# DeltaNet pairs: key-side exponentials first, query sides and due lower parts later

### What is the reference?

```python
gc = jnp.cumsum(to_chunks(g), axis=-1)
diff = gc[..., :, None] - gc[..., None, :]
decay = jnp.where(incl, jnp.exp(jnp.where(incl, diff, 0.0)), 0.0)
kb = kc * bc[..., None]
m = jnp.where(strict, jnp.einsum('nbhid,nbhjd->nbhij', kb, kc) * decay, 0.0)
t_inv = lax.linalg.triangular_solve(eye + m, jnp.broadcast_to(eye, m.shape), left_side=True, lower=True,
                                    unit_diagonal=True)
u = jnp.einsum('nbhij,nbhje->nbhie', t_inv, vc * bc[..., None])
w = jnp.einsum('nbhij,nbhjd->nbhid', t_inv, kb * jnp.exp(gc)[..., None])
qk = jnp.einsum('nbhid,nbhjd->nbhij', qc, kc) * decay

def step(state, inp):
    ...
    o_i = (jnp.einsum('bhcd,bhde->bhce', q_i * jnp.exp(g_i)[..., None], state)
           + jnp.einsum('bhij,bhje->bhie', qk_i, v_new))
```

### What was edited?

The bounds and exponentials are split into four parts, keys of both directions first and queries after; the query bounds are made behind the key sides, the products of the query sides behind the first mask (`D_U` times `lm`). The call of `lower_gates` at the spot head is taken out, so that what was due there is made by the call at turn, behind the sum with the identity. ACT takes the exponentials in four calls of half the width, and those for `D_QEG` still follow them.

```diff
--- before.py
+++ after.py
@@ -134,7 +134,7 @@
            a_sq=1, a_ss=1, a_rt=1, a_ok=1, tr_mm=6, tr_ev=6, v_rt=1, v_ok=1,
            at_s=12, at_m=12, at_e=24, at_t=12, at_pt=12, at_pv=12, at_n=24, at_o=3,
            b_mm=3, b_v=3, b_t=3, b_ev=3,
-           d_x=9, d_d0=6, d_e=12, d_m=6, d_mt=3, d_t1=3, d_ct=30, d_w=15, d_we=30,
+           d_x=9, d_d0=12, d_e=18, d_m=6, d_mt=3, d_t1=3, d_ct=30, d_w=15, d_we=30,
            d_tt=15, d_uu=15, d_u=30, d_t=30, d_uvk=6, d_uve=3, d_uwe=6, d_kd=6,
            s_ws=12, s_vn=6, s_z=6, s_st=6, s_o=6, s_or=6,
            oc_sq=2, oc_v=4, oc_mm=3, oc_ev=3, gsig=4,
@@ -1107,7 +1107,7 @@
                         link(nc.gpsimd.tensor_tensor(D_KW[d], ktok[:, t], bc(beg[:, t, h4], DK), ALU.mult))
                     for d in range(2):
                         t = TILE[pair][d]
-                        wait(pool, "d_e", layer, 4 * pair + 3 + d)
+                        wait(pool, "d_e", layer, 6 * pair + 5 + d)
                         nc.gpsimd.tensor_tensor(D_QEG[d], D_QEG[d], cv[:, 0:4, TCOL[t]:TCOL[t] + P], ALU.mult)
                     for s in range(1, LAST + 1):
                         for d in range(2):
@@ -2321,9 +2321,10 @@
 
                 for pair in range(3):
                     gates_of(pair, "head")
-                    for x in range(2):
-                        wait(act, "d_d0", layer, 2 * pair + x + 1)
-                        go(d_mq[x], d_mq[x], ACT.Exp).then_inc(S["d_e"], 1)
+                    for x in range(4):
+                        part = d_mq[x % 2][:, 256 * (x // 2):256 * (x // 2 + 1)]
+                        wait(act, "d_d0", layer, 4 * pair + x + 1)
+                        go(part, part, ACT.Exp).then_inc(S["d_e"], 1)
                     for d in range(2):
                         go(D_QEG[d], v3(B[2 + 3 * d][:, :], 4), ACT.Exp).then_inc(S["d_e"], 1)
                     gates_of(pair, "in")
@@ -2897,25 +2898,26 @@
                                                    bc(gcs[r, TILE[pair][d], 4 * d:4 * d + 4], CHUNK), ALU.subtract)
                     link(last)
                     for d in range(2):
-                        v.tensor_tensor(D_QK[d], D_VT[d], inclB[:, d].unsqueeze(1).to_broadcast([P, DNH, CHUNK]), ALU.min)
                         v.tensor_scalar(D_M[d], D_VT[d], -1.0, 0.0, ALU.mult, ALU.min).then_inc(S["d_d0"], 1)
-                    lower_gates(splits_by(pair, "head"))
                     wait(dve, "d_x", layer, 3 * pair + 3)
                     for x in range(2):
-                        wait(dve, "d_e", layer, 4 * pair + x + 1)
+                        wait(dve, "d_e", layer, 6 * pair + x + 1)
                         for h in range(DNH):
                             n = 4 * x + h
                             last = v.scalar_tensor_tensor(D_M[x][:, h], lane_bank(3, keys_of[x], 0)[:, h], beta[:, TILE[pair][x], n:n + 1], D_M[x][:, h],
                                                           ALU.mult, ALU.mult)
                         last.then_inc(S["d_m"], 1)
-                    for x in range(2):
-                        v.tensor_tensor(D_QK[x], lane_bank(3, keys_of[x], 1), D_QK[x], ALU.mult)
+                    for d in range(2):
+                        v.tensor_tensor(D_QK[d], D_VT[d], inclB[:, d].unsqueeze(1).to_broadcast([P, DNH, CHUNK]), ALU.min).then_inc(S["d_d0"], 1)
                     wait(dve, "d_m", layer, 2 * pair + 2)
                     eye = eyeP.unsqueeze(1).to_broadcast([P, DNH, CHUNK])
                     wait(dve, "d_mt", layer, pair + 1)
                     for d in range(2):
                         last = v.tensor_tensor(D_U[d], lane_bank(4, d), lm[:, 0, 1 - d].unsqueeze(1).to_broadcast([P, DNH, CHUNK]), ALU.mult)
                     link(last)
+                    for x in range(2):
+                        wait(dve, "d_e", layer, 6 * pair + 3 + x)
+                        v.tensor_tensor(D_QK[x], lane_bank(3, keys_of[x], 1), D_QK[x], ALU.mult)
                     for d in range(2):
                         last = v.tensor_tensor(D_U[d], D_U[d], eye, ALU.add)
                     last.then_inc(S["d_t1"], 1)
```

### What does the profiler show before the change?

One profiled execution on the slowest core, in us unless ns is written; L12 is line 12 of the kernel. 1 busy time (PEld: TensorE's weight loads), 2 busy tenths in 40 slices (PEclk: granted clock), 3 DMA queues, 4 the chain that ended last, 5 costly groups with the idle time before them and its releaser, 6 DMA issues.

```text
span 1753.5 us, 32485 instructions
## 1 busy us (share of the span) xinstructions
PE 1691.1 (96%) x14079; PEld 1438.7 (82%) x14079; DVE 1062.1 (61%) x1479; ACT 796.1 (45%) x1105; POOL 253.0 (14%) x220
## 2 busy tenths in 40 slices
PE   5999999999999999999999999999999999999997
PEld 3889788889988999887999688889978665567885
DVE  1877567558645343424967656657738644346887
ACT  2446742236344232225355733236446534335775
POOL 2620032132000000001620042230003000000001
PEclk9999999999999999999999999999999999999999
DMA  9562162214753434337551162216748999999994
GB/s 363 196 231 105 49 230 73 98 50 169 264 180 97 138 102 144 122 119 279 177 203 55 49 230 81 91 50 221 263 148 292 385 355 347 375 325 394 382 379 198
DMA packets 175401, 351.07 MB, mean 200 GB/s; under 512 B 5241, under 2 KB 60561, under 8 KB 174752
## 3 DMA queue, kind: packets, MB, share of 16 engines
q1 hardware_dynamic: 171024, 334.50, 53.3%
q0 software_dynamic: 4240, 14.56, 2.3%
HBM read 320.46 MB, written 28.58 MB: 199 GB/s over the span
## 4 chain that ended last, share of the span: by engine, by line
PE 78%; DMA 10%; DVE 4%; ACT 4%; issue 3%; SPq 1%; POOL 1%; DVEq 0%; POOLq 0%; ACTq 0%
PE bank L1267 6%; PE bank L1269 5%; PE bank L1268 5%; PE bank L1747 4%; PE bank L1749 4%; PE bank L1896 4%; PE bank L1748 3%; PE bank L1307 3%; PE bank L1309 3%; PE bank L1308 3%; PE bank L1865 3%; PE bank L1868 3%; PE bank L1866 3%; DMA ring<-in_moe_w_up 3%; PE bank L1180 2%
## 5 line engine op out<-in xcount | busy, mean ns | idle before, releaser
L2060 ACT ACTIVATE ring_split<-ring 128x1024 fp32r<-128x1024 f32 (+2 forms) x85 | 119.3, 1430 | 172.3 <-DMA ring<-in_ffn_w_up 100.4
L1269 PE MATMUL bank<-hT_hi,ring_split 128*128 128x384 f32 x576 | 194.4, 337 | 0.0
L3081 DVE TENSOR_TENSOR ring_split<-ring,ring_split 128x2048 fp32r<-128x2048 f32 (+1 forms) x27 | 71.7, 2685 | 140.8 <-ACT ring_split L2060 140.8
L1267 PE MATMUL bank<-hT_hi,ring_split 128*128 128x384 f32 x384 | 141.2, 368 | 0.0
L1309 PE MATMUL bank<-ring_split,hT_hi 128*128 128x256 f32 x480 | 135.2, 282 | 0.0
L1268 PE MATMUL bank<-hT_lo,ring_split 128*128 128x384 f32 x384 | 128.7, 335 | 0.0
L853 DVE TENSOR_TENSOR ring_split<-ring,w_upper_a 128x2048 fp32r<-128x2048 f32 (+2 forms) x54 | 96.5, 1814 | 51.9 <-PE bank L1896 32.1
L1747 PE MATMUL bank<-hT_hi,ring_split 128*128 128x384 f32 x352 | 120.0, 341 | 1.5 <-DVE hT_lo L3066 1.5
L1749 PE MATMUL bank<-hT_hi,ring_split 128*128 128x384 f32 x352 | 119.2, 339 | 0.0
L1748 PE MATMUL bank<-hT_lo,ring_split 128*128 128x384 f32 x352 | 117.8, 335 | 0.0
L1307 PE MATMUL bank<-w_gran,hT_hi 128*128 128x256 f32 x384 | 107.7, 280 | 1.3 <-ACT ktok L2060 1.3
(11 more groups left out here) (476 smaller groups left out, 4339.9 us busy)
## 6 DMA issues: line engine op xcount, KB each, us to landing
ring<-in_w_in SPq DMA_DIRECT2D x28, 2048.0 KB, 9.1
ring<-in_ada_w SPq DMA_DIRECT2D x24, 2048.0 KB, 11.4
ring<-in_moe_w_down SPq DMA_DIRECT2D x18, 1536.0 KB, 9.5
ring<-in_moe_w_gate SPq DMA_DIRECT2D x26, 1024.0 KB, 8.0
ring<-in_moe_w_up SPq DMA_DIRECT2D x26, 1024.0 KB, 10.9
ring<-in_w_branch SPq DMA_DIRECT2D x8, 1536.0 KB, 9.1
ring<-in_ffn_w_gate SPq DMA_DIRECT2D x11, 1024.0 KB, 5.4
ring<-in_ffn_w_up SPq DMA_DIRECT2D x11, 1024.0 KB, 7.9
```

Of the source, the lines that this page charges most:

```text
L1267: mm(out, hi, hT_hi[:, k], start=k == 0, stop=False)
L1269: last = mm(out, lo, hT_hi[:, k], start=False, stop=k == KT - 1)
L2060: return go(out, in_, ACT.Copy)
```

### How long did it take before?

| what | value |
|---|---|
| median of 3 runs | 1756.6 us (1751.78 to 1761.83) |
| the profiled execution's own time | 1755.32 us |
| its span in the trace | 1753.5 us |
| PE busy | 1691.1 us (96%) |
| DVE busy | 1062.1 us (61%) |
| ACT busy | 796.1 us (45%) |
| POOL busy | 253.0 us (14%) |
| the chain that ended last | PE 78%, DMA 10%, DVE 4%, ACT 4%, issue 3% |

### Faster or slower?

The kernel now needs 0.98% more time.

The changed kernel took 1772.42 us, the median of 5 runs (1770.95 to 1777.87), beside 1757.12 us for the kernel before (5 runs). The ratio is 1.0098, with a 95% interval of 1.0075 to 1.0120: about 17 us slower. The ratios here are estimated from the single runs and are not quotients of the two medians, which differ by 15.3 us. The profiled execution took 1777.87 us (span 1776.1 us) and is the slowest of the five, so its trace shows the loss at its fullest.

What follows compares the result with a forecast made beforehand. The prediction took PE, busy 96% of the span, to set the time. Late lower parts, net of the wait won (11 us), plus first-pair waits (1 us) made about +12 us: 1768 us, range 1761 to 1774.

Steps and rivals of the forecast that it cites:

- The wait before the transposes goes: Second and third pairs, both layers: PE's 0.76 us wait for the key sides vanishes, gaining 3.0 us at most.
- One lower part is missing when the turn steps begin: Second and third pairs: turn steps begin a tile whose lower part, one short by the fill table, is not yet made.
- Each of these costs 2.75 us net: Second and third pairs, both layers: PE goes on at 301.15, not 298.4, net of the wait won; 11 us in all.
- The first pairs lose 0.5 us each to POOL: First pair, each layer: later query scaling and masked copies make PE wait an estimated 0.5 us, 1 us over two layers.
- Two more lower parts are covered by the turn steps: Behind the missing lower part: two further ones cost nothing, hidden by 3 us of turn steps.
- The sum of 12 us: Whole kernel: 11 us from late lower parts plus 1 us from the first pairs, about +12 us.
- The strongest other side: Turn steps: lower parts are there in time, only the wait goes, 1753.6 us; a result within 0.5% was given 0.25.

### Why was the prediction right in kind and too low in size?

The forecast was 1768 us (1761 to 1774), 11.4 us above the kernel before. The median of 1772.42 us lies high in that range, the profiled execution with 1777.87 us above it, and the ratio says about 17 us.

The main cause of the loss is the place of one call: the lower part of a gate-weight tile, which the turn steps need, was made behind the identity instead of ahead of the key sides. In the second and third pair of both layers PE stood 4.1 to 4.2 us for it (16.6 us in all), and in or behind each wait the granted clock fell to 0.50, at which the steps took 0.32 us and not 0.17 us each. With that call put back ahead of the first mask and all else of the change kept, the kernel took 0.9985 times the time before (0.9967 to 1.0003); with only that call taken out of the kernel before, 1.0082 times (1.0052 to 1.0112); the whole change gave 1.0098 times (1.0075 to 1.0120).

- *The wait before the transposes goes, at most 3.0 us.* Right: it is gone. It was never a gain in hand, though. With the lower parts in time, PE waits up to 0.7 us for POOL's masked copies one step later, and the second pair of layer 0 takes 14.48 us up to its first growth products, against 14.52 us before.
- *One lower part is missing when the turn steps begin, in the second and third pair but not in the first.* Right, and it followed from counting the fill table against the calls, not from a busy share: PE waited for the lower part at exactly those four places.
- *Each of these costs 2.75 us net, 11 us in all.* This is the step that failed, as a size: the duration taken for the identity was too short, and the fall of the clock stood at nothing without a reason. Measured in the profiled execution: 4.97, 6.09, 5.45 and 6.03 us, together 22.5 us. Two terms make the difference.
  - The wait itself ended later than reckoned: the turn steps began 11.50 us behind the first bound of the pair and not 8.11 us (298.35 - 290.24) as before, which is 3.39 us and not 2.75 us. The sum had taken 1.47 us for mask and identity, from the second pair before the change, where the identity took 0.76 us, and 0.75 us for the query products, together 2.22 us; from the start of the mask to the lower part it was 2.78 us (296.88 to 299.66). In the changed kernel the identity took 1.39 us, beside POOL's masked copies (297.96 to 299.45). In all 36 pairs of the six traces it took 0.76 us where POOL was idle meanwhile (8 pairs) and 1.24 us or more where POOL was at work. The kernel before had this in plain sight in its first pair: the identity took 1.24 us there (from 240.22), with POOL's copies running from 239.63 to 241.18.
  - The granted clock was left out. With 17 products of no use put into the idle wait, the turn steps began just as late and lasted 3.32 us, not 4.89 us, and each of the four places came to 3.40 us. So of the 22.5 us in the profiled execution 13.6 us (4 x 3.40) are the wait, and 22.5 - 13.6 = 8.9 us are the clock. That the clock falls when PE is left idle there, and not when it is kept at work, is shown by this pair of traces; how much other executions pay was timed only as 1.0078 against 1.0098, with intervals that overlap, though the mean granted clock of their runs agrees (median 0.994 with the products, 0.990 without).
- *The first pairs lose 0.5 us each to POOL.* Right up to the first growth products: 0.55 and 0.57 us, with query scaling 1.8 us later than before. It is not all that the first pairs cost: up to the start of the next pair layer 0 had lost nothing (57.17 us against 57.33) and layer 1 1.53 us, with a wait of PE of 2.05 us whose cause no run shows.
- *Two more lower parts are covered by the turn steps.* Right: in the second pair of layer 0 DVE was idle for 3.4 us behind the last of them.
- *The sum of 12 us* is thus too low: the ratio says 17 us (13 to 21), the two medians 15.3 us. With the wait at 3.40 us and the clock held up it would have been 4 x 3.40 + 1.1 = 14.7 us; the kernel with the 17 products measured 1.0078 times, 13.7 us.
- *The strongest other side, 1753.6 us if the parts are there in time:* with the call put back ahead of the first mask the condition held, and the ratio of 0.9985 is close to the 0.9983 that 1753.6 us would be. That is luck, if it is a gain at all: the interval holds 1, and the pairs were no shorter (14.48 us against 14.52), since the wait for POOL took the place of the one that went.

On the clock, the Trainium skill, page "TensorE: Matmul & The Clock Gate", section "What's actually happening", has two states of the array's clock, 1.2 GHz when it has been idle and 2.4 GHz when it has been busy. The trace agrees, with 0.50 and 1.00 as the levels and a fall in or behind each of the four idle waits. On the identity, the Trainium skill, page "GPSIMD Engine Reference", section "1. Specifications", says that GpSimd shares its SBUF interfaces with VectorE and contends with VectorE instructions that have two SBUF inputs or run in a 2-port mode. The trace agrees on the two inputs, since the sum with the identity (two SBUF inputs) took 1.39 us beside POOL and 0.76 us alone, while the mask just before it (one input from PSUM) took 0.76 us in both kernels, with POOL at work beside it each time.

### What carries over to other kernels?

Before a call of "work that is due by now" is moved, count for each consumer how many units it will ask for at each spot and how many are there: a margin of three tiles was already used up here when the next two spots began. Where a busy TensorE gets a new wait, price it with the slower steps behind it, not only with the idle time: here 1.57 to 2.69 us on top of 3.40 us at each place. And when an operation is moved in time, take its duration from a place where the same neighbour runs beside it.

### What did the runs show of the hardware that was not expected?

- The granted clock fell to 0.50 behind an idle wait of 2.86 us (the kernel before, with only the call taken out) as behind one of 4.17 us (the changed kernel); in both cases the turn steps of the second pair of layer 0 lasted 4.89 us instead of 3.32 us. The clock was still 1.00 while PE stood idle in that pair; PE was already busy again when it fell.
- The length of a wait alone does not tell. In the first pair of layer 1 the clock stayed at 1.00 behind a wait of 2.05 us in the changed kernel, and fell to 0.50 behind one of 1.78 us with the call put back.
- The cost of the fall differs from place to place in one execution: 4.97 us in the second pair of layer 0 and 6.09 us in the third, for waits of 4.17 and 4.13 us. In the third pair the clock had begun to fall while PE still stood idle, and the steps were slow from the first one:

```profile
367.39 0.69 PE L1267 MATMUL bank<-hT_hi,ring_split 128*128 128x384 f32 x1 [4.13 <-DVE ring_split L2756]
367.88 0.52 PE L1268 MATMUL bank<-hT_lo,ring_split 128*128 128x384 f32 x1
368.20 0.52 PE L1269 MATMUL bank<-hT_hi,ring_split 128*128 128x384 f32 x1
```

- VectorE and GpSimd instructions that both read two SBUF operands took longer side by side, and not always both. With GpSimd at work beside it the identity took 1.24 to 1.88 us instead of 0.76 us, and one lower part 1.68 us (with the call put back, and in the first pair of the changed kernel) instead of 1.22 us. Beside two lower parts the query scaling of GpSimd took 3.60 us instead of 2.50 us (with the call put back), while the two lower parts took 2.35 us, about as long as alone (three in 3.48 us).
